# One wide product for the key projection of a hybrid decoder step: 512 moving columns for each load of high weights

## What was changed

The two activations become one tile of two halves, at the same addresses. For each row tile, one product with the high weights moves both halves, 512 columns, into a whole bank: the first 256 columns of the bank collect high weights by high activations, the other 256 collect high weights by low activations. The product with the low weights moves `m_hi` and is added into the first 256 columns. At read-out ACT copies the first halves of both banks to the keys' tile, DVE adds the second halves to it, waits for that on its own chain semaphore, and then multiplies by the reciprocal root in place. DVE's read waits for ACT's copy on a new semaphore. The values' chunks use the same tiles as before, in the old way.

```diff
-        m_hi = at("m_hi", 0, [128, KT, MEM], f32r)
-        m_lo = at("m_lo", 8192, [128, KT, MEM], f32r)
+        m_both = at("m_both", 0, [128, 2, KT, MEM], f32r)
+        m_hi, m_lo = m_both[:, 0], m_both[:, 1]
...
+            def key_copy(l, j, k):
+                b = 2 * (k % 2)
+                act.wait_ge(pe_done, 2 * k + 2)
+                act.activation(kts[l][:, 2 * j:2 * j + 2], ps[:, b:b + 2, 0:MEM], ACT.Copy).then_inc(key_part, 1)
...
                 norm_hi(f"g{l}", lambda k: hs[:, k - G:k - G + 2], a_hi, (4, 6))
-                for k in range(KX + 1, MIX):
+                key_copy(l, K_OF[l][0], KX)
+                for i, k in enumerate(range(KX + 1, MIX)):
                     step(0, k)
+                    key_copy(l, K_OF[l][i + 1], k)
...
                     step(0, K_NEXT, lambda: root("ffn0", 1.0 / D))
+                    key_copy(1, 0, K_NEXT)
...
             def keys(l, j, k):
-                return dve.tensor_tensor(kts[l][:, 2 * j:2 * j + 2], banks(k, MEM), over_pair(rstm), ALU.mult)
+                b, kt = 2 * (k % 2), kts[l][:, 2 * j:2 * j + 2]
+                dve.wait_ge(key_part, KT * l // 2 + j + 1)
+                chain(dve.tensor_tensor(kt, kt, ps[:, b:b + 2, MEM:2 * MEM], ALU.add))
+                chain.wait()
+                return dve.tensor_tensor(kt, kt, over_pair(rstm), ALU.mult)
...
+            def wide_keys(beside=None):
+                def body(k, s):
+                    h, bank = (2 * k + s) % 4, 2 * (k % 2) + s
+                    if beside and s == 1:
+                        beside()
+                    for i in range(KT):
+                        c = slice(i * 128, i * 128 + 128)
+                        pe.matmul(ps[:, bank, :].rearrange("p (h c) -> p h c", h=2), whi[h][:, c], m_both[:, :, i, :],
+                                  start=i == 0, stop=i == KT - 1, skip_group_check=True)
+                        last = pe.matmul(ps[:, bank, 0:MEM], wlo[h][:, c], m_hi[:, i, :], start=False, stop=i == KT - 1,
+                                         skip_group_check=True)
+                    return last
+                return body
...
-                by_m = proj(m_hi, m_lo, MEM)
+                by_m = wide_keys()
...
-                chunk(0, KX, proj(m_hi, m_lo, MEM, lambda: folded_sum(f"lo{l}", ig)))
+                chunk(0, KX, wide_keys(lambda: folded_sum(f"lo{l}", ig)))
```

More of the change, by code:

```diff
@@ L306, in build @@
         rounds_known = sem("rounds_known")
+        key_part = sem("key_first_halves")
         g_in, g_exp, sp_in, sp_exp, ya_done, gs_cp = (sem(n) for n in (
```

## The program it belongs to

```python
def memory_kv(mem, g_mem, w_k, w_v):
    m = rms_norm(mem, g_mem)
    k = (m @ w_k).reshape(bsz, N_MEM, N_MEM_HEADS, MEM_HEAD_DIM)
    v = (m @ w_v).reshape(bsz, N_MEM, N_MEM_HEADS, MEM_HEAD_DIM)
    return k, v
```

## Where the time went without the edit

| | |
|---|---|
| runs of the kernel | 987.47 us median of 3 (986.74 to 988.13) |
| the profiled execution | 988.46 us, span 986.7 us from the first to the last instruction |
| granted TensorE clock, mean over the span | 0.993 |
| PE busy | 972.8 us, 99% of the span |
| DVE, ACT, POOL busy | 524.0, 382.8, 91.1 us |

### Profiler output for the unedited kernel

How to read it: one execution, slowest core, us unless ns; L and a number is a source line. 1 busy time by engine, 2 the same in 40 slices (tenths; PEclk the granted TensorE clock), 3 DMA queues, 4 the chain that set the end, 5 groups by cost and what they waited for, 6 DMA issues and landing times.

```text
span 986.7 us, 23586 instructions
## 1 busy us (share of the span) xinstructions
PE 972.8 (99%) x10123; PEld 795.0 (81%) x10123; DVE 524.0 (53%) x907; ACT 382.8 (39%) x573; POOL 91.1 (9%) x103
## 2 busy tenths in 40 slices
PE   8999999999999999999999999999999999999996
PEld 8999999699999999999999988854564564465454
DVE  5999865478666665667797745521221111222113
ACT  6776443356555554444864514520010020011003
POOL 5222021001000000011031211200000000000000
PEclk8999999999999999999999999999999999999998
DMA  9445669945555564345465997869999999999981
GB/s 363 167 156 187 245 239 386 399 154 209 178 191 184 202 234 161 129 140 198 146 247 211 356 388 282 331 244 382 425 422 397 426 422 422 418 423 422 414 376 46
DMA packets 34826, 279.31 MB, mean 283 GB/s; under 512 B 3936, under 2 KB 4192, under 8 KB 6960
## 3 DMA queue, kind: packets, MB, share of 16 engines
q1 hardware_dynamic: 33776, 273.00, 70.9%
q0 software_dynamic: 960, 4.97, 1.3%
HBM read 272.46 MB, written 5.50 MB: 282 GB/s over the span
## 4 chain that ended last, share of the span: by engine, by line
PE 94%; DVE 2%; ACT 2%; issue 1%; DMA 1%; SPq 0%; DVEq 0%; ACTq 0%
PE ps L2174 29%; PE ps L1726 17%; PE ps L1727 17%; PE ps L1728 17%; PE ps L2095 2%; PE ps L1972 1%; PE ps L2006 1%; PE ps L1992 1%; PE ps L1946 1%; PE ps L2194 1%; PE ps L2186 1%; ACT whi L646 1%; PE ps L1871 1%; DMA raw<-dense_in_dram 1%; DVE wlo L1061 1%
## 5 line engine op out<-in xcount | busy, mean ns | idle before, releaser
L1061 DVE TENSOR_TENSOR wlo<-raw,whi 128x1024 fp32r<-128x1024 f32 (+1 forms) x180 | 238.0, 1339 | 85.8 <-ACT whi L646 79.7
L1726 PE MATMUL ps<-a_hi,whi 128*128 128x264 f32 x928 | 267.0, 288 | 3.1 <-DVE a_lo L1101 2.4
L1727 PE MATMUL ps<-a_lo,whi 128*128 128x264 f32 x928 | 264.3, 285 | 0.0
L1728 PE MATMUL ps<-a_hi,wlo 128*128 128x264 f32 x928 | 264.2, 285 | 0.0
L646 ACT ACTIVATE whi<-raw 128x1024 fp32r<-128x1024 f32 (+1 forms) x179 | 191.7, 1084 | 134.2 <-PE ps L1728 126.3
L1726 PEld LDWEIGHTS ps<-a_hi,whi 128*128 128x128 f32 x928 | 176.1, 190 | 5.1 <-issue 1.6
L1727 PEld LDWEIGHTS ps<-a_lo,whi 128*128 128x128 f32 x928 | 176.2, 190 | 0.3
L1728 PEld LDWEIGHTS ps<-a_hi,wlo 128*128 128x128 f32 x928 | 175.3, 189 | 0.0
L2174 PE MATMUL ps<-raw,xg 128*32 128x352 f32 x1280 | 98.2, 460 | 0.4 <-ACT xg L961 0.4
L2174 PE MATMUL ps<-wide,xg 128*32 128x352 f32 x1280 | 97.0, 459 | 0.0
L2174 PEld LDWEIGHTS ps<-wide,xg 128*32 128x32 f32 x1280 | 41.2, 110 | 52.0 <-issue 51.7
(11 more groups left out here) (334 smaller groups left out, 1514.3 us busy)
## 6 DMA issues: line engine op xcount, KB each, us to landing
raw<-dense_in_dram SPq DMA_DIRECT2D x59, 1024.0 KB, 4.8
raw<-moe_in_dram SPq DMA_DIRECT2D x32, 1408.0 KB, 11.0
wide<-moe_in_dram SPq DMA_DIRECT2D x32, 1408.0 KB, 9.7
raw<-gu_in_dram SPq DMA_DIRECT2D x22, 1024.0 KB, 4.8
raw<-moe_in_dram SPq DMA_DIRECT2D x12, 1536.0 KB, 11.0
wide<-moe_in_dram SPq DMA_DIRECT2D x12, 1536.0 KB, 13.9
raw<-cache_in_dram SPq DMA_DIRECT2D x12, 1024.0 KB, 8.5
wcache<-cache_in_dram SPq DMA_DIRECT2D x12, 1024.0 KB, 7.5
```

The source lines that it names most:

```text
L1061: dve.tensor_tensor(wlo[m % 4][:, 0:w], raw[:, k % RAWS, c:c + w], whi[m % 4][:, 0:w].bitcast(f32), ALU.subtract).then_inc(lo_done, 1)
L1726: pe.matmul(out, w_hi, m_hi_, start=first, stop=False)
L1727: pe.matmul(out, w_hi, m_lo_, start=False, stop=False)
L1728: return pe.matmul(out, w_lo, m_hi_, start=False, stop=last)
```

## Timing with the edit

Change in run time: +0.23%.

The changed kernel took 989.78 us (median of 11 runs, 989.01 to 990.36), the kernel before 987.26 us on the same chip (11 runs, 986.74 to 988.58): a ratio of 1.0023 (95% interval 1.0014 to 1.0032). It is slower, by 0.23%: 2.3 us by the ratio, 2.5 us between the two medians.

What follows compares the result with a forecast made beforehand. PE was taken to bound the kernel (94% of the chain of waits). Two delays of 1.19 us less four gains of 0.26 gave 2.38 - 1.04 = +1.3 us, so 988.8; range 986.8 to 991.9, 0.82 in all.

Steps and rivals of the forecast that it cites:

- a stall in KX+2 of each layer: Third key chunk, both layers: PE waits for DVE's longer first key read; 2.38 us lost in all.
- no gain in the wide product: Rival, key chunks: the array pays both fixed parts, so only the stalls remain; +2.4 us, 989.9; chance 0.11.
- The links of the read-out: First key read: ACT's copy 0.60 us, DVE's addition and multiplication 0.68 each, 0.04 between dependent steps.
- Lateness of KX+2: Start of the third key chunk: 1.19 us later than before, in each layer.
- the hand-over from ACT to DVE: First key read, layer 0: copy ends at 111.62, DVE's addition begins at 111.65.
- The term that was mis-sized: Key chunks: a 512-column product takes 221.2 ns (213.3 to 225.4), saving 16.2 ns a triple, 0.26 us a chunk.
- The four gains that reach the end: KX+2 and KX+3 in layer 0, KX+2 in layer 1, chunk 30: 0.26 us each, 1.04 together.
- PE's idle time: Ahead of the third key chunk, once in each layer: PE stands still for 1.7 us.
- Covers: Other waits behind the later read-out, in later key chunks, chunk 30 and POOL's fold: hidden, no further PE stall.
- the stall doesn't come: Rival, first key read: DVE or ACT 1.7 us earlier, whole gain stands; -2.1 us, 985.4; chance 0.11.
- the wide product is far cheaper: Rival, key chunks: 131 ns a product, columns overlapping the next product's; about -2.7 us, 984.8; chance 0.03.
- the clock falls: Rival, KX+2: stall lowers the clock to 1.2 GHz; once 991.6, twice 994.4; chance 0.13, of it 0.09 once.

## Looking back

### Why the prediction was right, and where it was off

The forecast was +1.3 us with a stall in KX+2 of each layer, 988.8 (986.8 to 991.9); the runs gave +2.3, 989.78. Sign and mechanism held. The size was beyond the +0.2 to +2.0 that I had called no change that can be measured: the interval of the ratio lies clear of 1. The time is inside the range because that was made wide enough for other outcomes too, one of which, no gain in the wide product, had 989.9. By the time alone that rival would have looked right; the traces refute it.

**Where the time goes.** Shown, by four kernels: the copy moved ahead of `norm_hi` takes the loss away, the release at the addition shortens the stall by exactly the link that it removes, the later copy lengthens it by its own delay, and the old read-out leaves the gain bare.

**The links of the read-out.** Lateness of KX+2, with the 0.11 us that the first product without a hidden weight load costs (0.34 us to the next start, in place of 0.23): measured from the first key product, layer 0 has 12.96 + 0.11 against 11.81, 1.26 us; layer 1 has 13.03 + 0.11 against 11.83, 1.31 us. I had 1.19 for each. The copy took 0.58, the addition and the multiplication 0.69 each, 0.04 between them, all within 0.02 of the forecast. What was short is the hand-over from ACT to DVE: the addition began 0.13 us behind the end of the copy (110.78 to 110.91, and 521.22 to 521.35 in layer 1), where the forecast had 0.03.

**The term that was mis-sized is the wide product.** I took the price of a plain fp32 product of 256 columns, 221 ns, and called 225.4 the upper bound, on the argument that 256 more columns can add no more than one cycle each. The product took 229 and lay outside my bounds. A triple saves 9 ns in place of 16, a chunk 0.14 us (chunk 30) or 0.15 (the three behind the stalls) in place of 0.26, below the 0.19 that I gave as the lower end. The four gains that reach the end are then 0.58 in place of 1.04, and with 1.26 + 1.31 lost the terms add up to the +1.99 of the key stretches, from which they are read. Of the 0.65 us between forecast and key stretches, 0.46 come from this term and 0.19 from the read-out. The 0.3 us from 1.99 to the 2.3 of the runs lie within the interval (1.4 to 3.2).

**PE's idle time** was forecast as 1.7 us and was 1.24 and 1.30. Of the 0.47 in layer 0, 0.28 is the same term: PE, gaining less, came to the wait later. The rest is how idle time is counted. I took in the 0.11 of the first weight load, which the trace books on the first product, and the trace counts from the modelled end of the last product, 111.15, 0.16 behind the moment at which the next would have started. The later read-out takes 0.07 of that back.

**Covers.** All held. KX+3 and MIX began without a wait, chunk 30 kept its gain (5.69 to 5.56 us), and DVE read it out at 236.2 as computed (236.1). POOL's fold had 3.94 us left of its 6.34.

**Rivals.** That the wide product gains nothing is refuted: it gains 1.11 us where nothing stalls. That the stall doesn't come is refuted for the change as written. With the copy moved it came true, and the gain is 0.81 us, or 1.11 with the early release, where this rival had counted 2.1. That the wide product is far cheaper, 131 ns, is refuted: its starts lie 229 to 234 ns ahead of the next. The Trainium skill, "TensorE: Matmul & The Clock Gate", section "Back-to-back issue gap", states a sustained gap of about 131 ns for 512 columns, which no run here comes near. The same section of the Trainium skill states an isolated gap of about 216 ns, and that is 13 ns or more below what the traces show. That the clock falls did not happen at 1.24 and 1.30 us of stall, but with stalls of 3.18 and 3.19 us it did. Where between the two it begins was not tried.

### What to carry to other kernels

Before adding a second engine to a read-out, ask what stands ahead of the new instruction in that engine's hand-written order: here a copy of 0.6 us could have run 3.6 us earlier (106.60 against 110.20) and was put behind two instructions that waited for the very engine that it serves. Give PSUM banks free at the last instruction that reads PSUM, not at the last one of the read-out. And what is gained ahead of a wait is given back there if what ends the wait does not move with the gain (here `group_norm` and the copy behind it), so price a gain only where no such wait follows in the same stretch.

### What the runs showed of the hardware that I had not expected

A product's fixed part is not the same for long and short ones. Starts lie 119 ns apart for fp32r products of 256 columns, 229 and 118 ns where 512 and 256 alternate, and 234 ns where all have 512. Halving the count of weight loads for the same columns is thus worth 3 ns a wide product (237 against 234) when all are wide; one load of three less is worth 9 ns a triple in the mixture. And a stall of 3.2 us among full work cost not only itself, in the one profile that has it: the clock went to its lower level for about 3 us in both layers, 1.5 to 1.6 us of time each, when PE was already working again.
